# Token tiles interleaved over partitions, token loads in blocks of four, weight rows of a tile four rows apart

## The chip, the cores and the metric

The kernel runs on the 8 cores of one Trainium2 chip. Every core runs the same program on data of its own, and none waits for another. The metric is the device time of the slowest core in microseconds. Each core has TensorE (PE, with PEld for its weight loads), VectorE (DVE), ScalarE (ACT), GpSimd (POOL) and SyncE (SP), which here issues nearly all transfers; 16 DMA engines move the data from HBM to the core's SBUF.

## The reference

One encoder layer over 256 tokens of width 4096: windowed attention with a gate, then a per-layer embedding.

```python
h = rms_norm(x, norm_g[0])
u = h @ w_in                       # 4096 -> q 4096, k 1024, v 1024, z 4096
q, k, v, z = split(u)              # q and k are normed per head of 128
s = q.k * scale - slope * |t - s|  # masked where |t - s| > 128
pr = softmax(concat(s, sink))[..., :-1]
x = x + ((pr @ v) * silu(z)) @ w_out
gate = sigmoid(rms_norm(x, ple_norm_g[0]) @ w_gate)
out = x + (p[0] @ w_proj) * gate
```

## The kernel before

A core owns 64 of the 256 tokens and one half of the output's 2048 columns; cores 2g and 2g+1 share the tokens of group g. It computes keys and values for all tokens and the rest for its own. All products are of float32 data split into a high and a low part, so every weight that arrives is split on the core.

**Feature tiles.** The contraction over 4096 features goes in KT = 32 tiles of 128 features, one feature per partition. Tile kt holds the features 128·kt to 128·kt+127, partition q the feature 128·kt+q. Tokens lie in memory as `xT[kt]`, 128 rows of 256 tokens (1 KB); weights as `w_a[phase, kt]`, 128 rows of 1024 columns (4 KB), and `w_b[phase, kt]`, 128 rows of 1536 columns (6 KB). Each such tile is one contiguous stretch.

**Units.** The work is a list `UNITS` of 456 weight tiles, and every engine goes through it in this order. Phases 0 to 3 of the input projection take the units a and b of each of the 32 tiles; each phase covers a quarter of the heads, and its attention runs during the phase that follows. Then come `w_out` (128 units), `w_gate` and `w_proj`. The last eight gate units read 512 of the 1024 columns that a row of their block holds.

**The path of one unit.** SP loads it into the ring `raw_w` of 11264 columns (`raw(u)`, issued at L327). ACT casts it to the high part `w_hi` (`hi`, L420). DVE subtracts to get the low part `w_lo` (`lo`, L587), and counts `lo_done`, which both lets PE start and frees the room in `raw_w`. PE multiplies (L770, L771, L780 to L782) and counts `unit_done`, which frees the room in the rings `w_hi` and `w_lo` of 5120 columns. `ring()` works out for each unit its place and how many earlier units must be done before its load may start (`RAW_AFTER`); SP waits for that many `lo_done` just before L327. Eleven units of 1024 columns fit in `raw_w`, or the a and b of some 4.4 tiles.

**Tokens, in phase 0.** Before the load of a of tile kt, SP loads `xT[kt]` (L324) into one of eight slots (`x_st`, `X_RING`), four in `S` and four in `kvs`. From tile 8 on it first waits until the tile eight earlier is used: `x_lo`, `x_squared` and `x_kept`. ACT scales the tile by `g1` into the high part (`token_hi`, L424), DVE makes the low part (`token_lo`, L591 and L593) ahead of the unit's weights and counts `x_lo`; POOL copies the own tokens to `xo` (L348, `x_kept`), squares the tile (L350, L352, `x_squared`) and adds it up (L355). `g1` holds the norm's weights, one column per tile; it comes by a load that ACT issues at L528 and waits for.

**Adding x.** When unit kt = 8 of `w_out` is through, `add_x` adds the residual to the output's banks by 32 matmuls in four calls (L793): a tile's own tokens are multiplied by an identity matrix and land in 128 neighbouring columns of the bank.

```python
sp.dma_start(x_st(kt), xT[kt]).then_inc(x_in[kt % X_RING], 16)
...
sp.wait_ge(lo_done, RAW_AFTER[u])
sp.dma_start(raw(u), source(unit)).then_inc(raw_in[u % RAW_SEMS], 16)
```

Of the kernel before, what the change touches and what calls it, by code (L numbers as in the profile page):

```python
# [24 lines left out]
P = 128  # L25
# [29 lines left out]
X_RING = 8  # L55
# [66 lines left out]
def ring(cols):  # L122

    at, after, held, start = [], [], [], 0
    for u, unit in enumerate(UNITS):
        if start + unit.cols > cols:
            start = 0
        end = start + unit.cols
        under = [v for v in held if at[v] < end and start < at[v] + UNITS[v].cols]
        at.append(start)  # L130
        after.append(max([v + 1 for v in under] + after[-1:], default=0))
        held = [v for v in held if v not in under] + [u]
        start = end
    return at, after


RAW_AT, RAW_AFTER = ring(RAW_COLS)
W_AT, W_AFTER = ring(W_COLS)
RAW_SEMS = max(u - after for u, after in enumerate(RAW_AFTER)) + 1

# [5 lines left out]
def encoder_layer(nc, xT, w_a, w_b, w_out, w_gate, w_proj, pT, g1T, g2T, q_gT, k_gT, sink, key_pos, own_pos, out):  # L146
    ctx = ExitStack()
    with ctx:
# [3 lines left out]
        def sem(name):  # L152
            return ctx.enter_context(nc.semaphore(name))
# [43 lines left out]

        def x_st(kt):

            slot = kt % X_RING  # L200
            return S[:, slot, :] if slot < 4 else kvs[:, (slot - 4) // 2, (slot % 2) * SEQ:(slot % 2 + 1) * SEQ]
# [3 lines left out]
        g1, g2 = sb("g1", [P, KT]), sb("g2", [P, KT])  # L205
        qg, kg = sb("qg", [P, 1]), sb("kg", [P, 1])
# [17 lines left out]
        x_in = [sem(f"x_in{k}") for k in range(X_RING)]  # L224
        x_hi, x_lo, x_squared, x_kept = sem("x_hi"), sem("x_lo"), sem("x_squared"), sem("x_kept")
        own_squares, sums_ps, ms_ready, r_ready = sem("own_squares"), sem("sums_ps"), sem("ms_ready"), sem("r_ready")
        g1_in, vec_in, pos_in, p_in = sem("g1_in"), sem("vec_in"), sem("pos_in"), sem("p_in")
# [66 lines left out]
        @block.sync  # L294
        def _(sp):
            def source(unit):
                if unit.kind == "a":
                    return w_a[unit.part, unit.kt]
                if unit.kind == "b":
                    return w_b[unit.part, unit.kt]  # L300
                if unit.kind == "out":
                    return w_out[unit.part, unit.kt, unit.sub]
                if unit.kind == "proj":
                    return w_proj[unit.sub, unit.kt]
                if unit.part == 0:
                    return w_gate[unit.kt]
                block_of = w_gate[KT + (unit.part - 1) * KT // 2 + unit.kt // 2]
                return block_of[:, unit.kt % 2 * N:unit.kt % 2 * N + unit.cols]

            def store(piece):  # L310
                n = PIECE_NO[piece]
                _, lo, hi, col = piece
                sp.wait_ge(g_out, n + 1)
                sp.dma_start(out[:, col:col + hi - lo], gs[:, col:col + hi - lo]).then_inc(stored, 16)

            for u, unit in enumerate(UNITS):
                if unit.kind == "a" and unit.part == 0:
                    kt = unit.kt
                    if kt >= X_RING:

                        sp.wait_ge(x_lo, kt - X_RING + 1)
                        sp.wait_ge(x_squared, kt - X_RING + 1)
                        sp.wait_ge(x_kept, kt - X_RING + 1)
                    sp.dma_start(x_st(kt), xT[kt]).then_inc(x_in[kt % X_RING], 16)  # L324
                if RAW_AFTER[u] > 0:
                    sp.wait_ge(lo_done, RAW_AFTER[u])
                sp.dma_start(raw(u), source(unit)).then_inc(raw_in[u % RAW_SEMS], 16)  # L327
                if u == FIRST["gate", 1] + STORE_AFTER:
                    for piece in PIECES[0]:
                        store(piece)  # L330
            for piece in PIECES[1] + PIECES[2]:
                store(piece)
            sp.wait_ge(stored, 16 * len(PIECE_NO))
# [3 lines left out]
        def _(pool):  # L337
# [7 lines left out]
            for kt in range(KT):  # L345
                pool.wait_ge(x_in[kt % X_RING], 16 * (kt // X_RING + 1))
# [68 lines left out]
        def _(act):  # L415
            def hi(u):
                act.wait_ge(raw_in[u % RAW_SEMS], 16 * (u // RAW_SEMS + 1))
                if W_AFTER[u] > 0:
                    act.wait_ge(unit_done, W_AFTER[u])
                nc.scalar.activation(split(w_hi, u), raw(u), ACT.Copy).then_inc(hi_done, 1)  # L420

            def token_hi(kt):
                act.wait_ge(x_in[kt % X_RING], 16 * (kt // X_RING + 1))
                nc.scalar.activation(aT_top[:, kt, :], x_st(kt), ACT.Copy, scale=g1[:, kt:kt + 1])\  # L424
                  .then_inc(x_hi, 1)
# [102 lines left out]
            act.dma_start(g1[:, :], g1T).then_inc(g1_in, 16)  # L528
            act.wait_ge(g1_in, 16)
# [54 lines left out]
        def _(dve):  # L584
# [140 lines left out]
            dve.wait_ge(g1_in, 16)  # L725
# [41 lines left out]
        def _(pe):  # L767
# [19 lines left out]
            def add_x(part, sub):  # L787
# [3 lines left out]
                for b in range(2 * sub, 2 * sub + 2):  # L791
                    for k in range(N // P):
                        nc.tensor.matmul(ps[TOP, 4 * part + b, k * P:(k + 1) * P], xo[:, 16 * part + 4 * b + k, :], ident[:, :],  # L793
                                         start=False, stop=False)
# [125 lines left out]

            for u, unit in enumerate(UNITS):
# [89 lines left out]
```

## Time and profile before

| | us |
|---|---|
| median of 3 runs | 856.86 |
| lowest and highest | 852.98, 858.04 |
| profiled execution | 858.62 |
| its span on the slowest core (core 7) | 856.8 |
| spans of the other cores | 849.7 to 856.1 |
| busy on core 7: PE, DVE, ACT, POOL | 728.9, 715.5, 610.8, 246.8 |

The kernel reads 274.97 MB from HBM per core at a mean of 322 GB/s; 275.28 MB go through the queue that SP and ACT issue into, whose packets took 97.4% of the 16 engines' span. PE, DVE and ACT are each busy for most of the span, so the page alone does not tell which of them, or the transfers, the end hangs on. A span is shorter than its execution by what lies before the first and after the last instruction.

### The profile page before, as it was taken

How to read it: one execution, taken by the hardware profiler on the slowest of the kernel's cores; microseconds unless marked ns; L12 is line 12 of the kernel's file. 1: busy time of each engine (PE TensorE's matmuls, PEld its weight loads, DVE VectorE, ACT ScalarE, POOL GpSimd, SP SyncE). 2: the span in 40 equal slices, each digit the busy share in tenths (PEclk: the TensorE clock that was granted, in tenths of full speed). 3: DMA queues.
4: the chain of work that ended last, by engine and by line, in shares of the span. 5: the costliest groups of instructions: out<-in, count | busy, mean ns of one | idle time of the engine just before them, and what ended most of it. 6: DMA issues, size and time to landing. Idle time of an engine off the chain costs nothing.

```text
span 856.8 us, 8530 instructions; the slowest of 8 cores (849.7 to 856.8 us)
## 1 busy us (share of the span) xinstructions
PE 728.9 (85%) x2886; PEld 521.1 (61%) x2886; DVE 715.5 (84%) x686; ACT 610.8 (71%) x693; POOL 246.8 (29%) x189
## 2 busy tenths in 40 slices
PE   4877887899999899999899999887787787777687
PEld 3555555688777688777687777565464454444354
DVE  5989999978888878887978878979778788888786
ACT  4666667776776867776866776877866687767665
POOL 3656777154041064041072041062300000000310
PEclk9999999988899888899988899999999999999989
DMA  8999999999999999999999999999999999999993
GB/s 267 321 304 315 327 321 336 330 339 332 333 327 340 332 333 326 339 341 315 342 338 326 341 318 337 335 330 334 297 337 331 320 346 319 338 313 341 317 325 125
DMA packets 71868, 276.07 MB, mean 322 GB/s; under 512 B 8784, under 2 KB 13264, under 8 KB 71824
## 3 DMA queue, kind: packets, MB, share of 16 engines
q1 hardware_dynamic: 70672, 275.28, 97.4%
q10 hardware_dynamic: 1152, 0.24, 0.3%
q8 instruction: 23, 0.38, 0.2%
q14 instruction: 21, 0.17, 0.1%
HBM read 274.97 MB, written 0.52 MB: 322 GB/s over the span
## 4 chain that ended last, share of the span: by engine, by line
DMA 60%; DVE 24%; ACT 9%; PE 4%; issue 2%; SPq 0%; ACTq 0%; DVEq 0%
DMA raw_w<-in_w_b 38%; DVE w_lo L587 20%; DMA raw_w<-in_w_out 15%; ACT w_hi L420 8%; DMA raw_w<-in_w_gate 7%; PE ps L770 1%; PE ps L771 1%; DVE aT L591 1%; DVE qs L619 1%; PE ps L855 1%; PE ps L857 1%; PE ps L856 1%; DVE zs L624 0%; DVE over_aT L693 0%; DVE aT L593 0%
## 5 line engine op out<-in xcount | busy, mean ns | idle before, releaser
L587 DVE TENSOR_TENSOR w_lo<-raw_w,w_hi 128x1024 fp32r<-128x1024 f32 (+1 forms) x456 | 630.7, 1408 | 128.2 <-ACT w_hi L420 126.9
L420 ACT ACTIVATE w_hi<-raw_w 128x1024 fp32r<-128x1024 f32 (+1 forms) x456 | 529.0, 1170 | 230.3 <-DMA raw_w<-in_w_b 122.6
L770 PE MATMUL ps<-w_hi,aT 128*128 128x512 f32 x608 | 261.0, 429 | 37.7 <-DVE w_lo L587 30.4
L771 PE MATMUL ps<-w_lo,aT 128*128 128x512 f32 x608 | 250.0, 411 | 0.0
L770 PEld LDWEIGHTS ps<-w_hi,aT 128*128 128x128 f32 x608 | 122.1, 201 | 100.7 <-DVE w_lo L587 69.8
L770 PE MATMUL ps<-w_hi,goS 128*128 128x512 f32 x256 | 113.4, 443 | 42.8 <-DVE w_lo L587 40.0
L780 PE MATMUL ps<-w_hi,aT 128*128 128x512 f32 x256 | 109.6, 428 | 37.3 <-DVE w_lo L587 33.9
L771 PEld LDWEIGHTS ps<-w_lo,aT 128*128 128x128 f32 x608 | 122.4, 201 | 22.2
L782 PE MATMUL ps<-w_hi,aT 128*128 128x512 f32 x256 | 104.3, 407 | 0.0
L781 PE MATMUL ps<-w_lo,aT 128*128 128x512 f32 x256 | 104.1, 406 | 0.0
L770 PEld LDWEIGHTS ps<-w_hi,goS 128*128 128x128 f32 x256 | 48.9, 191 | 90.6 <-DVE w_lo L587 80.1
L771 PE MATMUL ps<-w_lo,goS 128*128 128x512 f32 x256 | 102.5, 401 | 0.0
L780 PEld LDWEIGHTS ps<-w_hi,aT 128*128 128x128 f32 x256 | 50.9, 199 | 66.0 <-issue 43.6
L782 PEld LDWEIGHTS ps<-w_hi,aT 128*128 128x128 f32 x256 | 50.8, 198 | 11.1
L781 PEld LDWEIGHTS ps<-w_lo,aT 128*128 128x128 f32 x256 | 51.2, 200 | 8.5
L771 PEld LDWEIGHTS ps<-w_lo,goS 128*128 128x128 f32 x256 | 49.4, 193 | 6.8
L355 POOL TENSOR_TENSOR over_P<-over_P 128x256 f32<-128x256 f32 x31 | 49.4, 1593 | 2.4
L390 POOL TENSOR_TENSOR zs<-zs,qs 128x512 f32<-128x512 f32 x4 | 5.2, 1298 | 147.3 <-ACT qs L483 147.3
L367 POOL TENSOR_TENSOR rstd<-ss,mhalf 128x8 f32<-128x8 f32 x4 | 6.6, 1662 | 113.7 <-DVE ss L642 113.7
L401 POOL TENSOR_TENSOR p_raw<-p_raw,mhalf 64x1 f32<-64x1 f32 x1 | 1.5, 1490 | 116.3 <-DVE p_raw L711 116.3
L398 POOL TENSOR_TENSOR goS<-kvs,goS 128x512 fp32r<-128x512 f32 x4 | 8.9, 2230 | 80.2 <-ACT goS L490 80.2
L394 POOL TENSOR_SCALAR zs<-zs,rinv 128x128 f32<-128x128 f32 x16 | 30.3, 1909 | 0.4
(128 smaller groups left out, 509.9 us busy)
## 6 DMA issues: line engine op xcount, KB each, us to landing
raw_w<-in_w_b SPq DMA_DIRECT2D x128, 768.0 KB, 12.5
raw_w<-in_w_a SPq DMA_DIRECT2D x128, 512.0 KB, 12.7
raw_w<-in_w_out SPq DMA_DIRECT2D x128, 512.0 KB, 14.7
raw_w<-in_w_gate SPq DMA_DIRECT2D x60, 512.0 KB, 15.2
S<-in_xT SPq DMA_DIRECT2D x16, 128.0 KB, 14.5
kvs<-in_xT SPq DMA_DIRECT2D x16, 128.0 KB, 14.1
raw_w<-in_w_proj SPq DMA_DIRECT2D x4, 512.0 KB, 15.0
raw_w<-in_w_gate SPq DMA_DIRECT2D x8, 256.0 KB, 12.9
```

The costliest lines, as they stand in the source:

```text
L355: pool.tensor_tensor(sq_sum, sq_sum, x_sq[:, kt % 2, :], ALU.add).then_inc(own_squares, 1)
L394: last = pool.tensor_scalar(zs[:, j, :], zs[:, j, :], rinv[:, j:j + 1], None, ALU.mult)
L398: pool.tensor_tensor(goS[:, p * HEADS:(p + 1) * HEADS, 1, :], go.rearrange("q (h t) -> q h t", t=OWN), goS[:, p * HEADS:(p + 1) * HEADS, 0 ...
L420: nc.scalar.activation(split(w_hi, u), raw(u), ACT.Copy).then_inc(hi_done, 1)
L587: nc.vector.tensor_tensor(split(w_lo, u), raw(u), split(w_hi, u).bitcast(F32), ALU.subtract).then_inc(lo_done, 1)
L591: nc.vector.scalar_tensor_tensor(aT_rest[:, kt, :], x_st(kt), g1[:, kt:kt + 1], aT_top[:, kt, :].bitcast(F32), ALU.mult, ALU.subtract)
L619: last = nc.vector.tensor_tensor(qs[hh * OWN:(hh + 1) * OWN], low_heads(2, hh, TOP), q_low[:, hh], ALU.add)
L770: nc.tensor.matmul(ps[:, bank, :], stationary, split(w_hi, u, col, N), start=first, stop=False)
L771: return nc.tensor.matmul(ps[:, bank, :], stationary, split(w_lo, u, col, N), start=False, stop=last)
L780: nc.tensor.matmul(ps[:, t, :], top, whi, start=kt == 0, stop=False)
L781: nc.tensor.matmul(ps[:, t, :], top, wlo, start=False, stop=False)
L782: nc.tensor.matmul(ps[:, t, :], rest, whi, start=False, stop=kt == KT - 1)
```

## The change

**Feature tiles.** Features are dealt to tiles in blocks of 512: with m = kt // 4 and i = kt % 4, partition q of tile kt holds feature 512·m + 4·q + i. The host's layout is as before; the kernel views its arrays in another way.

**Token loads.** The four tiles of a block lie side by side in a partition, so a block is one load of 512 KB in runs of 4 KB. Block 0 is still loaded as four tiles of 128 KB in runs of 1 KB (rows 4 KB apart), each with a semaphore of its own. Blocks alternate between `S` and `kvs`; a block is issued ahead of a of its first tile, and from block 2 on after the block two earlier is wholly used.

**Weight loads of a and b.** Still one load per unit and of the same size, but its 128 rows of 4 KB (6 KB) stand 16 KB (24 KB) apart in memory. Loads are grouped in `LOADS`, each group holding a single unit, so the rings are as before. `w_out`, `w_gate` and `w_proj` are unchanged.

**g1.** It is loaded as before, but into a scratch part of `zs`; four matmuls with every fourth column of the identity pick its rows apart, four DVE copies put them in place, and ACT and DVE wait for the last of these instead of the load.

**Adding x.** Each matmul of `add_x` writes every fourth column of its bank.

```diff
@@ -52,7 +52,8 @@
 RAW_COLS, W_COLS = 11264, 5120
-X_RING = 8
+X_BLOCK = 4
+X_BLOCKS = KT // X_BLOCK
 ATT_A, ATT_B = 6, 7
 PROJ_AT = 20
 LAST_SMALL = 8
@@ -119,24 +120,37 @@
 UNITS, FIRST = make_units()
-def ring(cols):
-    at, after, held, start = [], [], [], 0
-    for u, unit in enumerate(UNITS):
-        if start + unit.cols > cols:
+def make_loads():
+    return [(u,) for u in range(len(UNITS))]
+LOADS = make_loads()
+UNIT_ORDER = [(u,) for u in range(len(UNITS))]
+def ring(cols, groups):
+    at, after, held, start = {}, [], [], 0
+    for units in groups:
+        width = sum(UNITS[u].cols for u in units)
+        if start + width > cols:
             start = 0
-        end = start + unit.cols
-        under = [v for v in held if at[v] < end and start < at[v] + UNITS[v].cols]
-        at.append(start)
-        after.append(max([v + 1 for v in under] + after[-1:], default=0))
-        held = [v for v in held if v not in under] + [u]
-        start = end
+        end = start + width
+        under = [h for h in held if h[0] < end and start < h[1]]
+        after.append(max([h[2] + 1 for h in under] + after[-1:], default=0))
+        held = [h for h in held if h not in under] + [(start, end, max(units))]
+        for u in units:
+            at[u] = start
+            start += UNITS[u].cols
     return at, after
-RAW_AT, RAW_AFTER = ring(RAW_COLS)
-W_AT, W_AFTER = ring(W_COLS)
-RAW_SEMS = max(u - after for u, after in enumerate(RAW_AFTER)) + 1
+RAW_AT, RAW_AFTER = ring(RAW_COLS, LOADS)
+W_AT, W_AFTER = ring(W_COLS, UNIT_ORDER)
+LOAD_OF = {u: n for n, units in enumerate(LOADS) for u in units}
+RAW_SEMS = max(n - min(LOAD_OF[u] for u in range(after, len(UNITS))) for n, after in enumerate(RAW_AFTER)) + 1
 PIECES = {0: [(0, 0, N, 0), (1, 0, N, N)], 1: [(2, 0, N, 2 * N)],
@@ -195,14 +209,24 @@
         oT, go = kvs[:, 0, :], kvs[:, 1, :]
         z_low = S[0:OWN, :, :].rearrange("q j s -> q (j s)").rearrange("q (h j d) -> q h j d", h=2, d=HEAD_DIM)
+        def x_block(m):
+            return kvs[:, :, :].rearrange("q t c -> q (t c)") if m % 2 else S[:, :, :].rearrange("q j s -> q (j s)")
         def x_st(kt):
-            slot = kt % X_RING
-            return S[:, slot, :] if slot < 4 else kvs[:, (slot - 4) // 2, (slot % 2) * SEQ:(slot % 2 + 1) * SEQ]
+            return x_block(kt // X_BLOCK)[:, kt % X_BLOCK * SEQ:(kt % X_BLOCK + 1) * SEQ]
+        def x_here(engine, kt):
+            m = kt // X_BLOCK
+            if m == 0:
+                engine.wait_ge(x_first[kt], 16)
+            else:
+                engine.wait_ge(x_in[m % 2], 16 * ((m + m % 2) // 2))
         dist = sb("dist", [P, SEQ])
         ident, ones = sb("ident", [P, P]), sb("ones", [P, 1])
         g1, g2 = sb("g1", [P, KT]), sb("g2", [P, KT])
+        g1_rows = zs[:, 0, 0:KT]
         qg, kg = sb("qg", [P, 1]), sb("kg", [P, 1])
         slopes, nsink = sb("slopes", [P, PHASES * PAIRS]), sb("nsink", [P, PHASES * PAIRS])
         pos = sb("pos", [P, 1])
@@ -221,10 +245,12 @@
         raw_in = [sem(f"raw_in{k}") for k in range(RAW_SEMS)]
         hi_done, lo_done, unit_done = sem("hi_done"), sem("lo_done"), sem("unit_done")
-        x_in = [sem(f"x_in{k}") for k in range(X_RING)]
+        x_first = [sem(f"x_first{k}") for k in range(X_BLOCK)]
+        x_in = [sem("x_in_even"), sem("x_in_odd")]
         x_hi, x_lo, x_squared, x_kept = sem("x_hi"), sem("x_lo"), sem("x_squared"), sem("x_kept")
         own_squares, sums_ps, ms_ready, r_ready = sem("own_squares"), sem("sums_ps"), sem("ms_ready"), sem("r_ready")
-        g1_in, vec_in, pos_in, p_in = sem("g1_in"), sem("vec_in"), sem("pos_in"), sem("p_in")
+        g1_in, g1_picked, g1_ready = sem("g1_in"), sem("g1_picked"), sem("g1_ready")
+        vec_in, pos_in, p_in = sem("vec_in"), sem("pos_in"), sem("p_in")
         ident_zero, consts, nsink_ready = sem("ident_zero"), sem("consts"), sem("nsink_ready")
         slopes_ready = sem("slopes_ready")
         dist_step, p_hi, p_lo = sem("dist_step"), sem("p_hi"), sem("p_lo")
@@ -293,11 +319,13 @@
         @block.sync
         def _(sp):
-            def source(unit):
-                if unit.kind == "a":
-                    return w_a[unit.part, unit.kt]
-                if unit.kind == "b":
-                    return w_b[unit.part, unit.kt]
+            def source(unit, count):
+                if unit.kind in "ab":
+                    rows = (w_a if unit.kind == "a" else w_b)[unit.part].rearrange("k p c -> (k p) c")
+                    rows = rows.rearrange("(m q i) c -> m q i c", q=P, i=X_BLOCK)
+                    i = unit.kt % X_BLOCK
+                    return rows[unit.kt // X_BLOCK, :, i:i + count]
                 if unit.kind == "out":
                     return w_out[unit.part, unit.kt, unit.sub]
                 if unit.kind == "proj":
@@ -313,19 +341,31 @@
                 sp.wait_ge(g_out, n + 1)
                 sp.dma_start(out[:, col:col + hi - lo], gs[:, col:col + hi - lo]).then_inc(stored, 16)
-            for u, unit in enumerate(UNITS):
+            blocks = xT.rearrange("k p s -> (k p) s").rearrange("(m q i) s -> m q i s", q=P, i=X_BLOCK)
+            for n, units in enumerate(LOADS):
+                u = units[0]
+                unit = UNITS[u]
                 if unit.kind == "a" and unit.part == 0:
                     kt = unit.kt
-                    if kt >= X_RING:
-                        sp.wait_ge(x_lo, kt - X_RING + 1)
-                        sp.wait_ge(x_squared, kt - X_RING + 1)
-                        sp.wait_ge(x_kept, kt - X_RING + 1)
-                    sp.dma_start(x_st(kt), xT[kt]).then_inc(x_in[kt % X_RING], 16)
-                if RAW_AFTER[u] > 0:
-                    sp.wait_ge(lo_done, RAW_AFTER[u])
-                sp.dma_start(raw(u), source(unit)).then_inc(raw_in[u % RAW_SEMS], 16)
-                if u == FIRST["gate", 1] + STORE_AFTER:
+                    m = kt // X_BLOCK
+                    if m == 0:
+                        sp.dma_start(x_st(kt), blocks[0, :, kt]).then_inc(x_first[kt], 16)
+                    elif kt % X_BLOCK == 0:
+                        if m >= 2:
+                            sp.wait_ge(x_lo, X_BLOCK * (m - 1))
+                            sp.wait_ge(x_squared, X_BLOCK * (m - 1))
+                            sp.wait_ge(x_kept, X_BLOCK * (m - 1))
+                        sp.dma_start(x_block(m), blocks[m].rearrange("q i s -> q (i s)")).then_inc(x_in[m % 2], 16)
+                if RAW_AFTER[n] > 0:
+                    sp.wait_ge(lo_done, RAW_AFTER[n])
+                place = raw_w[:, RAW_AT[u]:RAW_AT[u] + len(units) * unit.cols]
+                data = source(unit, len(units))
+                if len(data.shape) == 3:
+                    place = place.rearrange("q (i c) -> q i c", i=len(units))
+                sp.dma_start(place, data).then_inc(raw_in[n % RAW_SEMS], 16)
+                if FIRST["gate", 1] + STORE_AFTER in units:
                     for piece in PIECES[0]:
                         store(piece)
             for piece in PIECES[1] + PIECES[2]:
@@ -343,7 +383,7 @@
             pool.memset(mhalf[:, :], -0.5).then_inc(consts, 1)
             for kt in range(KT):
-                pool.wait_ge(x_in[kt % X_RING], 16 * (kt // X_RING + 1))
+                x_here(pool, kt)
                 x_in_slot = x_st(kt)
                 pool.tensor_copy(xo[:, kt, :], x_in_slot[:, 0:OWN]).then_inc(x_kept, 1)
                 if kt == 0:
@@ -414,13 +454,14 @@
         @block.scalar
         def _(act):
             def hi(u):
-                act.wait_ge(raw_in[u % RAW_SEMS], 16 * (u // RAW_SEMS + 1))
+                n = LOAD_OF[u]
+                act.wait_ge(raw_in[n % RAW_SEMS], 16 * (n // RAW_SEMS + 1))
                 if W_AFTER[u] > 0:
                     act.wait_ge(unit_done, W_AFTER[u])
                 nc.scalar.activation(split(w_hi, u), raw(u), ACT.Copy).then_inc(hi_done, 1)
             def token_hi(kt):
-                act.wait_ge(x_in[kt % X_RING], 16 * (kt // X_RING + 1))
+                x_here(act, kt)
                 nc.scalar.activation(aT_top[:, kt, :], x_st(kt), ACT.Copy, scale=g1[:, kt:kt + 1])\
                   .then_inc(x_hi, 1)
@@ -525,8 +566,8 @@
                 part = gs[:, col:col + hi_ - lo]
                 nc.scalar.activation(part, part, ACT.Sigmoid, scale=r1).then_inc(g_sig, 1)
-            act.dma_start(g1[:, :], g1T).then_inc(g1_in, 16)
-            act.wait_ge(g1_in, 16)
+            act.dma_start(g1_rows, g1T).then_inc(g1_in, 16)
+            act.wait_ge(g1_ready, 1)
             def small_load(n):
                 if n == 0:
@@ -722,7 +763,15 @@
                 for hh in range(2):
                     last = nc.vector.memset(slopes[hh * OWN:(hh + 1) * OWN, j:j + 1], 2.0 ** (-8.0 * (2 * j + hh + 1) / N_HEADS))
             last.then_inc(slopes_ready, 1)
-            dve.wait_ge(g1_in, 16)
+            dve.wait_ge(g1_picked, 1)
+            per_block = P // X_BLOCK
+            for s in range(X_BLOCK):
+                last = nc.vector.tensor_copy(
+                    g1[s * per_block:(s + 1) * per_block, :].rearrange("q (m i) -> q m i", i=X_BLOCK),
+                    ps[0:per_block, ATT_A, 0:X_BLOCK * KT].rearrange("q (i m s) -> q m i s", i=X_BLOCK, s=X_BLOCK)[:, :, :, s])
+            last.then_inc(g1_ready, 1)
+            dve.wait_ge(g1_ready, 1)
             for u, unit in enumerate(UNITS):
                 if unit.kind == "a" and unit.part == 0:
                     token_lo(unit.kt)
@@ -789,8 +838,9 @@
                 pe.wait_ge(x_kept, KT)
                 pe.wait_ge(consts, 3)
                 for b in range(2 * sub, 2 * sub + 2):
-                    for k in range(N // P):
-                        nc.tensor.matmul(ps[TOP, 4 * part + b, k * P:(k + 1) * P], xo[:, 16 * part + 4 * b + k, :], ident[:, :],
+                    columns = ps[TOP, 4 * part + b, :].rearrange("t (q i) -> t i q", i=X_BLOCK)
+                    for k in range(X_BLOCK):
+                        nc.tensor.matmul(columns[:, k], xo[:, 16 * part + 4 * b + k, :], ident[:, :],
                                          start=False, stop=False)
             def products(u, unit):
@@ -918,6 +968,13 @@
                     last = nc.tensor.transpose(ps[:, 2 * c, j * OWN:(j + 1) * OWN], x1[:, k * P:(k + 1) * P], ident[0:OWN, 0:OWN])
                 last.then_inc(x1_tp, 1)
+            pe.wait_ge(consts, 1)
+            pe.wait_ge(g1_in, 16)
+            for i in range(X_BLOCK):
+                last = nc.tensor.matmul(ps[0:P // X_BLOCK, ATT_A, i * KT:(i + 1) * KT],
+                                        ident[:, :].rearrange("q (t i) -> q i t", i=X_BLOCK)[:, i], g1_rows,
+                                        start=True, stop=True)
+            last.then_inc(g1_picked, 1)
             for u, unit in enumerate(UNITS):
                 products(u, unit)
                 p, i = phase_of(u)
```

## Rows read from the trace of the kernel before

**Rows 1.** The page: span, busy time and share, 40 slices, ACT's weight cast

```profile
span 856.8 us, 8530 instructions; the slowest of 8 cores (849.7 to 856.8 us)
...
PE 728.9 (85%) x2886; PEld 521.1 (61%) x2886; DVE 715.5 (84%) x686; ACT 610.8 (71%) x693; POOL 246.8 (29%) x189
...
DMA  8999999999999999999999999999999999999993
GB/s 267 321 304 315 327 321 336 330 339 332 333 327 340 332 333 326 339 341 315 342 338 326 341 318 337 335 330 334 297 337 331 320 346 319 338 313 341 317 325 125
...
L420 ACT ACTIVATE w_hi<-raw_w 128x1024 fp32r<-128x1024 f32 (+1 forms) x456 | 529.0, 1170 | 230.3 <-DMA raw_w<-in_w_b 122.6
```

**Rows 2.** The waits of SP's queue: us in total, times, longest

```profile
SPq L327 <- DVE w_lo L587: 645.5, 437, 5.0
```

**Rows 3.** The DMA issues: queue, count, KB each, median us to landing

```profile
raw_w<-in_w_b SPq DMA_DIRECT2D x128, 768.0 KB, 12.5
raw_w<-in_w_a SPq DMA_DIRECT2D x128, 512.0 KB, 12.7
...
raw_w<-in_w_gate SPq DMA_DIRECT2D x60, 512.0 KB, 15.2
...
raw_w<-in_w_gate SPq DMA_DIRECT2D x8, 256.0 KB, 12.9
...
g<-in_g1T ACTq DMA_DIRECT2D x1, 16.0 KB, 3.2
```

**Rows 4.** Windows of core 7: us, busy PE PEld DVE ACT POOL, clock, DMA, GB/s

```profile
21.00:150.00 129.00, 103.80 (x394) 72.28 (x393) 120.45 (x119) 83.94 (x87) 89.21 (x86) 0.97 0.99 321
168.00:540.00 372.00, 353.56 (x1455) 276.98 (x1453) 307.42 (x260) 273.36 (x302) 104.10 (x57) 0.91 1.00 333
540.00:842.00 302.00, 237.19 (x907) 148.26 (x906) 250.16 (x234) 222.61 (x263) 42.21 (x26) 0.97 1.00 327
```

**Rows 5.** Lines in phase 0, core 7: busy us, mean ns, idle before, releaser

```profile
L587 DVE TENSOR_TENSOR w_lo<-raw_w,w_hi 128x1536 fp32r<-128x1536 f32 x29 | 58.9, 2032 | 9.0 <-ACT w_hi L420 9.0
...
L355 POOL TENSOR_TENSOR over_P<-over_P 128x256 f32<-128x256 f32 x29 | 46.4, 1599 | 2.3
...
L352 POOL TENSOR_TENSOR over_P<-kvs 128x256 f32<-128x256 f32 x16 | 17.0, 1064 | 0.0
```

**Rows 6.** Windows of core 0, columns as in rows 4

```profile
21.00:150.00 129.00, 103.55 (x396) 70.13 (x395) 121.36 (x120) 82.99 (x86) 89.36 (x84) 1.00 0.99 322
168.00:540.00 372.00, 365.00 (x1458) 303.27 (x1457) 306.17 (x257) 277.26 (x303) 98.24 (x57) 0.82 1.00 333
```

**Rows 7.** Waits of core 0 in phases 1 to 3

```profile
ACT w_hi L420 <- PE ps L771: 89.5, 144, 2.9
```

**Rows 8.** Waits of core 7 in phases 1 to 3

```profile
ACT w_hi L420 <- DMA raw_w<-in_w_b: 83.0, 74, 2.2
```

**Rows 9.** Window of core 6, columns as in rows 4

```profile
21.00:150.00 129.00, 105.12 (x396) 69.69 (x395) 120.19 (x119) 85.24 (x87) 103.59 (x88) 1.00 0.99 328
```

**Rows 10.** Window of core 7, columns as in rows 4

```profile
40.00:60.00 20.00, 15.09 (x55) 10.54 (x54) 16.09 (x17) 12.39 (x13) 12.64 (x13) 0.91 0.97 297
```

**Rows 11.** Timeline of ACT at the start: start us, duration us

```profile
0.73 0.41 ACTq L528 DMA_DIRECT2D g<-in_g1T  x1
...
3.79 1.28 ACT L424 ACT_TABLE_LOAD   x1 [3.79 <-DMA S<-in_xT]
...
5.09 0.51 ACT L424 ACTIVATE aT<-S,g 128x256 fp32r<-128x256 f32 x1
...
7.98 1.06 ACT L420 ACTIVATE w_hi<-raw_w 128x1024 fp32r<-128x1024 f32 x1 [2.38 <-DMA raw_w<-in_w_a]
...
9.95 1.48 ACT L420 ACTIVATE w_hi<-raw_w 128x1536 fp32r<-128x1536 f32 x1 [0.92 <-DMA raw_w<-in_w_b]
```

**Rows 12.** The instructions of L793: duration ns min/median/max

```profile
L793 PE MATMUL ps<-ident,xo x64: 272/273/323, 560.3 to 706.2; 128*64 128x128 f32 x64
```

**Rows 13.** DVE's small instructions in phases 1 to 3, core 7, as in rows 5

```profile
L639 DVE TENSOR_SCALAR ss<-ss,k_eps 128x2 f32<-128x2 f32 x6 | 1.1, 222 | 0.0
```

## Prediction

> **What bounds the kernel.** I read the page first, then the waits, then the windows stage by stage. The slices of the page [rows 1] show the DMA engines busy at nine tenths or more from the second slice to the last but one, while PE, DVE and ACT are at 85, 84 and 71%. A busy share alone does not say which engine sets the pace, so the waits come next: SP waits 645.5 us for DVE to free room in the ring `raw_w` [rows 2], and ACT's weight cast has 230.3 us of idle time before it, more than half of it ended by a load of `w_b` alone [rows 1]. Both ends of the ring wait; between them stands the queue of loads, 12.5 to 15.2 us from issue to landing [rows 3], some 4 MB at the rate below. The queue never runs dry, so bytes per second set the end. The windows give the rate [rows 4]: 333 GB/s on core 7 in phases 1 to 3 of the input projection at a DMA share of 1.00, but 321 in phase 0 (21 to 150 us), which loads the tokens beside the weights, and 327 after the projection.
>
> Two engines stand close behind. In phase 0 DVE is busy 120.45 of 129 us [rows 4], with 9.0 us idle before the wide weight subtraction [rows 5]; so if the DMA got faster there, DVE would end the gain after 129 − 120.45 = 8.5 us. In phases 1 to 3 core 0, with a span of 856.1 us almost as slow as core 7, has PE busy 365.00 of 372 us at a granted clock of 0.82, which lies between the two levels of 1.2 and 2.4 GHz [rows 6], and its ACT waits 89.5 us for PE [rows 7], where core 7's waits 83.0 us for loads of `w_b` [rows 8]. Loads and PE thus finish together on core 0: a gain of rate in phases 1 to 3 would be lost there, while one in phase 0, where PE is busy 103.55 of 129 us, passes through as an earlier start.
>
> **What the change removes.** 28 of the 32 token loads of 128 KB become seven of 512 KB, whose runs are 4 KB per partition where they were 1 KB; the first four tiles stay at 1 KB. The bytes are the same, so the gain can only be what short runs cost. No view prices a run by itself; phase 0 against phases 1 to 3 does. Upper end: the whole shortfall of core 7, 129 × (1 − 321/333) = 4.6 us. Core 6 runs phase 0 at 328 GB/s [rows 9]: 129 × (1 − 328/333) = 1.9 us. Part of core 7's shortfall lies in 40 to 60 us, 297 GB/s at a share of 0.97 [rows 10], the stretch of ACT's small loads, which stay. Lower end: 0, if the shortfall has nothing to do with run length. I take the mean of the two cores, 3.3 us, and 28/32 of it: **−2.9 us**. SP issues 21 DMAs fewer, but it spends most of its time waiting for room anyway [rows 2]: 0.
>
> **What it adds.** *Waits for the token ring.* Block m waits until block m−2 is used up: x_lo, x_squared and x_kept at 4(m−1). SP comes to that wait behind the load of b of tile 4m−1, which by the ring's arithmetic already waited for lo_done up to tile 4m−5 (m = 2: eight units, tiles 0 to 3); DVE splits a tile's tokens before its weights, so x_lo has passed. POOL's square and sum take 1.06 + 1.60 us a tile [rows 5] and its copy less than the square, at most 3.7 us, 15 for a block, against 17 us in which four tiles arrive, and it starts when the block lands, four tiles ahead. Cost 0. Were POOL late, all later weights of phase 0 would stand behind it on SP.
>
> *Lumps.* A block takes 0.524 MB / 333 GB/s = 1.6 us of DMA at once where 0.4 us came with each tile, so every fourth weight tile lands 1.2 us later than evenly and three come quicker. A tile is 1.442 MB with its tokens, 4.3 us; DVE needs about 120.45/28.5 = 4.2 us for one. The jitter is small against the 12.5 us that stand in the queue: 0. Uncovered it would be 7 × 1.2 = 8 us.
>
> *The start.* g1 is loaded in its old layout into `zs`, picked apart by four matmuls (eight records, as the 32 of the adding of x have 64) and copied by DVE in four pieces, before ACT's first scaling. Today g1 lands at about 0.73 + 3.2 = 3.9 us [rows 3, 11]. Add at most 8 × 0.27 us [rows 12] and four small DVE instructions at 0.22 us [rows 13], 3.1 us, then ACT's table load 1.28 and scaling 0.51: done at 8.8 us, where it ends at 5.6 now. But ACT sits idle until tile 0's weights land at 7.98 us, and b lands at 9.95 [rows 11]. The first cast is at most 0.8 us late and ends before b is there; I count 0, at most 1 us. The queue is full then and holds 384 KB more than before.
>
> *Strided output of the adding of x.* The 32 matmuls at L793 write every fourth column. Today they hold PE 64 × 0.273 us overlapped, at most 17.5 us [rows 12], in a stage where PE idles 302 − 237.19 = 65 us [rows 4]. At equal time 0; at twice the time 17.5 us more in four lumps of 4.4 us, less than the 15 us of loads that stand ahead: 0 on the path.
>
> *Weight rows four apart.* This is the large unknown. Each load of a and b, 128 of 512 KB and 128 of 768 KB [rows 3], 167.8 MB of the 276, read one contiguous stretch; now its runs of 4 or 6 KB stand 16 or 24 KB apart. Runs per load, bytes and partitions stay. At 333 GB/s these loads take 504 us, so each per cent of rate is 5.0 us. The trace has one kind of load with gaps, the last eight of the gate: 2 KB runs 4 KB apart, 256 KB, landing in 12.9 us where the whole ones of 512 KB take 15.2 [rows 3]. With others queued ahead that shows no gross loss, at a quarter of the new pitch. Lower bound: 333 GB/s rises to the 346 of the best slice [rows 1], 504 × (1 − 333/346) = −19 us, less where PE holds core 0 back. Upper bound: all at the worst rate of a full queue, 297 [rows 10]: 565 − 504 = +61 us. I take 0, by the gate's row, the only one that has gaps, and keep both ends for the range.
>
> The Trainium skill ("DMA: Bandwidth & Descriptors", Latency and other measured facts) speaks against the change here: copies of 128-partition tiles lost rate when rows stood a large power of two apart, 207 GB/s at 512 KiB against 214 in full, and half of it at 4 MiB. The trace has no load at such a pitch. If 16 KB already cost that 3%, an estimate by that page is +16 us and a time near 870.
>
> **Sum.** −2.9 + 0 = −3 us against the profiled execution, 858.6 us (its span of 856.8 and 1.8 around it): 855.6. That execution is 1.8 us above the median of the runs, 856.86, so the median should come to 853.9; I say **854 us**. One per cent, 8.6 us, is about what a measurement of this kernel can tell from no change.
>
> **Rivals.** *A, the spaced rows slow the reading of HBM* (slower). Place: the a and b loads of all four phases. For it: 60% of the bytes are touched, and cores 0 and 7 draw the same 333 GB/s there, though one waits for PE and the other for loads [rows 4, 6 to 8], as if the memory and not the core set it; its access order is what changes. Against it: the gate's last loads, and the wholly contiguous loads after 540 us, which run no faster (327). It reaches 1% slower from a rate lower by (8.6 + 2.9)/5.0 = 2.3%; at 4% it is +20 − 3 = +17 us, 871. *B, no gain*: phase 0's shortfall comes from DVE's 93% or the small loads and not from run length: 857. *C, more than the sum*: phase 0's whole shortfall goes and the spaced rows read 1.5% faster: −4.6 − 7.5 = −12 us, 845. PE on core 0 leaves it little room. *D, the change does not do what it says*: if the 4 KB runs still moved in pieces of 1 KB, the time would be B's.
>
> **Chances.** Forecast (−1 to −6 us) 0.45; B with D 0.19; A from 1% up 0.28, half of it above 875; C 0.08, half of it below 848. Leaving out the outer halves of A (0.14) and C (0.04) gives 848 to 875; the forecast's own range is 851 to 856. Faster by over 1% is C, 0.08; slower by over 1% is A, 0.28; within it the rest, 0.64.
>
> **What would show it.** Right: phase 0 at 325 to 333 GB/s on core 7, phases 1 to 3 still at 333 but some 3 us earlier; ACT's first cast between 7.9 and 9 us; next to no wait of SP for DVE's token split or POOL. A shows as fewer GB/s in all of phases 1 to 3 at a DMA share of 1.00, longer landings of `in_w_a` and `in_w_b` and more ACT waits for them, with the stage after 540 us still at 327. Lumps that matter would show a DMA share under 0.97 in phase 0. The prediction is wrong first of all if the rate of phases 1 to 3 moves by more than 2%.

## The result: 4.1% slower

| | before | changed |
|---|---|---|
| median of the runs, us | 855.44 | 891.85 |
| lowest and highest | 852.98, 858.04 | 891.22, 893.59 |
| ratio, 95% interval | | 1.0409 [1.0353, 1.0465] |
| profiled execution | 858.62 | 891.22 |
| span of its slowest core | 856.8 (core 7) | 889.4 (core 4) |
| mean span of the 8 cores | 852.8 | 872.5 |

In some executions the cores of one die end over 1% later at a lower granted clock; the medians here keep these and the ratios leave them out, and the profiled one of the changed kernel counts among them, though those that do not took just as long, 887.71 to 891.95 us.

The forecast was 854 us, with a range of 848 to 875. The page of the changed kernel, to be held against [rows 1], shows where the time went:

```profile
span 889.4 us, 8512 instructions; the slowest of 8 cores (853.6 to 889.4 us)
...
DMA  8999999999999999999999999999999999999993
GB/s 196 329 329 311 296 317 313 278 297 304 300 306 304 303 314 310 305 324 309 313 310 329 304 293 325 339 327 338 322 344 327 340 328 339 331 335 333 336 338 123
```

The DMA engines are as busy as before, and move less: slices 8 to 17 hold 278 to 314 GB/s, where they held 326 to 340 before. From slice 26 on (from 556 us; the last load of b is issued at 558 us), the rate is back at 322 to 344. The windows of core 4, with the columns of [rows 4]:

```profile
0.00:21.00 21.00, 8.37 (x32) 6.04 (x33) 10.75 (x46) 7.68 (x8) 5.50 (x15) 1.00 0.85 187
21.00:150.00 129.00, 100.72 (x370) 69.00 (x368) 105.89 (x111) 77.22 (x80) 78.73 (x82) 0.94 1.00 314
150.00:168.00 18.00, 14.10 (x55) 10.22 (x56) 15.45 (x15) 12.56 (x13) 9.70 (x10) 0.98 0.93 291
168.00:540.00 372.00, 339.73 (x1345) 266.87 (x1344) 288.65 (x247) 256.97 (x294) 93.22 (x57) 0.87 0.99 308
540.00:842.00 302.00, 245.40 (x958) 159.29 (x956) 254.97 (x238) 226.50 (x266) 34.80 (x22) 0.97 1.00 333
```

Core 7 before, in the first 21 us and between phases 0 and 1:

```profile
0.00:21.00 21.00, 9.39 (x30) 7.06 (x31) 11.60 (x44) 10.28 (x11) 7.27 (x18) 1.00 0.84 264
150.00:168.00 18.00, 14.94 (x65) 10.91 (x64) 17.07 (x19) 13.91 (x22) 4.06 (x4) 1.00 1.00 325
```

Taken as missing bytes at 333 GB/s, the start costs 21 × (264 − 187)/333 = 4.9 us, phase 0 129 × (321 − 314)/333 = 2.7 us, the 18 us behind it 18 × (325 − 291)/333 = 1.8 us and the 372 us of phases 1 to 3 372 × (333 − 308)/333 = 27.9 us; after 540 us 302 × (333 − 327)/333 = 5.4 us come back. That is 32 of the 32.6 us between the spans. No tokens are loaded in phases 1 to 3, so the bulk is lost where only weights come in. The DMA issues name the loads, to be held against [rows 3]:

```profile
raw_w<-in_w_b SPq DMA_DIRECT2D x128, 768.0 KB, 13.8
raw_w<-in_w_a SPq DMA_DIRECT2D x128, 512.0 KB, 14.1
raw_w<-in_w_out SPq DMA_DIRECT2D x128, 512.0 KB, 14.2
```

Loads of a take 1.4 us longer from issue to landing (12.7 before), those of b 1.3 us. The waits of core 4 in phases 1 to 3:

```profile
ACT w_hi L461 <- DMA raw_w<-in_w_b: 63.9, 53, 2.9
...
ACT w_hi L461 <- DMA raw_w<-in_w_a: 29.9, 28, 2.5
...
ACT w_hi L461 <- PE ps L820: 18.1, 32, 2.9
```

The wait for b is to be held against [rows 8]; the other two were these, on core 7 before:

```profile
ACT w_hi L420 <- DMA raw_w<-in_w_a: 9.3, 22, 1.2
...
ACT w_hi L420 <- PE ps L771: 3.6, 6, 1.7
```

ACT's waits for a have tripled, and those for loads as a whole changed little, 93.8 us against 92.3, though fewer weights arrive in the 372 us. The waits for PE grew as well, from 3.6 to 18.1 us; core 0 before waited 89.5 us for PE [rows 7] and still drew 333 GB/s [rows 6], so such a wait does not by itself lower the rate. And the cores have come apart (spans and granted clock of all cores of the changed kernel):

```profile
core 0: 860.5 us, clock 0.959
core 1: 877.8 us, clock 0.959
core 2: 871.1 us, clock 0.960
core 3: 853.6 us, clock 0.961
core 4: 889.4 us, clock 0.925
core 5: 877.2 us, clock 0.920
core 6: 883.8 us, clock 0.918
core 7: 866.6 us, clock 0.917
```

Core 3 holds 334 GB/s in phases 1 to 3, core 4 has 308:

```profile
168.00:540.00 372.00, 346.24 (x1466) 272.06 (x1465) 308.75 (x262) 273.85 (x307) 109.64 (x58) 0.95 0.99 334
```

In each pair of cores that share tokens, one ends 12 to 17 us after the other, where it was 4 to 7 us before. The mean span grew by 20 us, the slowest by 33: some two fifths of the slowest core's loss is unevenness.

### The profile page after: what moved, and what is told of

It is laid out like the page before. It is cut to its first block, busy times and chain, and to the rows that moved or that the text cites. A ratio compares the mean times of both kernels' runs of the same rounds, so it can differ in the third digit from the quotient of the medians.

```text
span 889.4 us, 8512 instructions; the slowest of 8 cores (853.6 to 889.4 us)
## 1 busy us (share of the span) xinstructions
PE 744.9 (84%) x2894; PEld 532.8 (60%) x2894; DVE 714.6 (80%) x690; ACT 609.7 (69%) x693; POOL 232.6 (26%) x189
## 4 chain that ended last, share of the span: by engine, by line
DMA 58%; DVE 18%; PE 12%; ACT 9%; issue 2%; SPq 0%; ACTq 0%; DVEq 0%
DMA raw_w<-in_w_b 38%; DVE w_lo L628 14%; DMA raw_w<-in_w_out 12%; DMA raw_w<-in_w_gate 8%; ACT w_hi L461 8%; PE ps L819 4%; PE ps L820 3%; PE ps L829 1%; PE ps L831 1%; PE ps L830 1%; DVE qs L660 1%; PE ps L905 1%; PE ps L907 1%; PE ps L906 1%; DVE zs L665 0%
## 5 line engine op out<-in xcount | busy, mean ns | idle before, releaser
L819 PE MATMUL ps<-w_hi,aT 128*128 128x512 f32 x608 | 263.4, 433 | 59.0 <-DVE w_lo L628 52.1
L820 PE MATMUL ps<-w_lo,aT 128*128 128x512 f32 x608 | 252.9, 416 | 0.0
L819 PEld LDWEIGHTS ps<-w_hi,aT 128*128 128x128 f32 x608 | 123.8, 204 | 122.0 <-DVE w_lo L628 90.8
L829 PE MATMUL ps<-w_hi,aT 128*128 128x512 f32 x256 | 113.3, 443 | 33.8 <-DVE w_lo L628 30.0
L820 PEld LDWEIGHTS ps<-w_lo,aT 128*128 128x128 f32 x608 | 124.2, 204 | 22.7
L831 PE MATMUL ps<-w_hi,aT 128*128 128x512 f32 x256 | 107.3, 419 | 0.0
L830 PE MATMUL ps<-w_lo,aT 128*128 128x512 f32 x256 | 107.1, 418 | 0.0
L829 PEld LDWEIGHTS ps<-w_hi,aT 128*128 128x128 f32 x256 | 52.7, 206 | 66.2 <-issue 41.2
L831 PEld LDWEIGHTS ps<-w_hi,aT 128*128 128x128 f32 x256 | 52.7, 206 | 11.7
L830 PEld LDWEIGHTS ps<-w_lo,aT 128*128 128x128 f32 x256 | 53.1, 207 | 8.4
L395 POOL TENSOR_TENSOR over_P<-over_P 128x256 f32<-128x256 f32 x31 | 41.1, 1324 | 2.4
L434 POOL TENSOR_SCALAR zs<-zs,rinv 128x128 f32<-128x128 f32 x16 | 28.4, 1786 | 0.4
```

The source lines that it names most:

```text
L395: pool.tensor_tensor(sq_sum, sq_sum, x_sq[:, kt % 2, :], ALU.add).then_inc(own_squares, 1)
L434: last = pool.tensor_scalar(zs[:, j, :], zs[:, j, :], rinv[:, j:j + 1], None, ALU.mult)
L819: nc.tensor.matmul(ps[:, bank, :], stationary, split(w_hi, u, col, N), start=first, stop=False)
L820: return nc.tensor.matmul(ps[:, bank, :], stationary, split(w_lo, u, col, N), start=False, stop=last)
L829: nc.tensor.matmul(ps[:, t, :], top, whi, start=kt == 0, stop=False)
L830: nc.tensor.matmul(ps[:, t, :], top, wlo, start=False, stop=False)
```

## The experiments

Ratios are to the kernel before, timed beside each; brackets are 95% intervals. Edits are shown in short, by their main lines. "Contiguous" means that the host lays a tile's rows one behind the other again.

### Undoing the spacing in the changed kernel

```diff
-                    return rows[unit.kt // X_BLOCK, :, i:i + count]
+                    return (w_a if unit.kind == "a" else w_b)[unit.part, unit.kt]   # host: rows in tile order
```

> The changed kernel with everything but the spacing: the host lays the weight rows of a tile one behind the other again, in the interleaved order, so a and b are read in one stretch each; token blocks, g1 and the adding of x stay as changed. Theory 1 (the rows of a, 16 KB apart, read slowly): all of the loss goes, 333 GB/s in phases 1 to 3, 850 to 856 us. Theory 2 (any gap costs, a and b alike): the same, 850 to 856. Theory 3 (token blocks, the later start or the strided output cost): stays near 885 to 892.

Measured: 853.16 us, ratio 0.998 [0.9964, 0.9995]. The whole loss goes, and a gain of 0.2% is left; theory 3 falls. So the token blocks, the later g1 and the strided adding of x cost nothing by themselves, and the spaced rows are needed for the loss. Windows of its slowest core, and its issues:

```profile
21.00:150.00 129.00, 104.26 (x399) 72.18 (x398) 119.45 (x119) 81.99 (x86) 97.55 (x86) 0.99 0.98 326
168.00:540.00 372.00, 340.62 (x1453) 256.32 (x1452) 308.19 (x261) 274.56 (x303) 103.92 (x57) 1.00 1.00 334
```

```profile
raw_w<-in_w_b SPq DMA_DIRECT2D x128, 768.0 KB, 12.4
raw_w<-in_w_a SPq DMA_DIRECT2D x128, 512.0 KB, 12.7
```

334 GB/s in phases 1 to 3 again, and 326 in phase 0 where core 7 before had 321.

Only a contiguous, then only b:

> The changed kernel with only the rows of a one behind the other again; b stays at 24 KB. Theory 1: 850 to 857 us, like the version with both. Theory 2: b carries 60 per cent of the spaced bytes, so some 875 us. Theory 3: stays at 885 to 892.

> The changed kernel with only the rows of b one behind the other again; a stays 16 KB apart. If a costs the same as in the kernel before (1.3 per cent): 864 to 868 us. If a costs more beside the other parts of the change: 875 or more.

Measured: 863.73 us, 1.0100 [1.0072, 1.0128], and 882.44 us, 1.0299 [1.0233, 1.0365]. Against the version with both contiguous, b's spacing costs 1.010/0.998 = 1.2% and a's 1.030/0.998 = 3.2%, though a has 40% of the spaced bytes. Theory 1, a alone, and theory 2, by bytes, are both wrong. The slowest core with only a spaced, in phases 1 to 3:

```profile
168.00:540.00 372.00, 325.84 (x1366) 247.44 (x1367) 293.01 (x251) 259.53 (x295) 97.99 (x57) 0.97 0.99 314
```

It has 314 GB/s at a granted clock of 0.97, while core 0 before had 333 at 0.82 [rows 6]: the clock is not what lowers the rate.

### The spacing alone, in the kernel before

```diff
-                    return w_a[unit.part, unit.kt]
+                    return w_a[unit.part, unit.kt // 4, :, unit.kt % 4 * A_COLS:(unit.kt % 4 + 1) * A_COLS]
-            "w_a": _np.stack(w_a),
+            "w_a": laid(_np.stack([spaced(w, 4, 0) for w in w_a])),   # four tiles' rows side by side
```

> The kernel before with one thing changed: the host interleaves four tiles of a, so a load of a reads 128 runs of 4 KB that stand 16 KB apart; tokens, g1 and b as before. Theory 1: the whole loss of the change and a little more, 888 to 896 us, about 308 GB/s in phases 1 to 3. Theory 2: 40 per cent of it, some 870 us. Theory 3: 855 us.

> The kernel before with one thing changed: b is read in 128 runs of 6 KB that stand 24 KB apart; a as before. Theory 1: no change, 852 to 858 us. Theory 2: 60 per cent of the loss, some 878 us. Theory 3: 855 us.

> The kernel before with both kinds of weight rows spaced as in the changed kernel (a 16 KB, b 24 KB apart) and tokens, g1 and the adding of x as before. Alone they cost 1.3 and 0.8 per cent. Theory 6 (two spaced loads that are under way at once, on the two cores that share a memory, hinder each other more than a spaced one hinders a contiguous one): the whole loss of the change and the token blocks' small gain on top, 888 to 897 us. Theory 7 (something else of the change costs about 2 per cent when weights are spaced): the sum of the parts, 870 to 876.

| rows spaced | us | ratio |
|---|---|---|
| a, 16 KB | 868.76 | 1.0134 [1.0091, 1.0176] |
| b, 24 KB | 862.32 | 1.0084 [1.0058, 1.0110] |
| both | 873.36 | 1.0219 [1.0193, 1.0245] |

Spacing alone slows the kernel, with the loads' sizes, runs and number unchanged (70672 packets on the queue before, and with both spaced). Both together cost the sum of the two, so theory 7 holds and theory 6 falls: half of the change's 4.1% is still missing.

### Which pitch costs

The same edit with two, eight or sixteen tiles side by side, or with unused data behind every four rows.

> The kernel before with only two tiles of a interleaved, so the runs of 4 KB stand 8 KB apart. Theory 4: a smaller loss than at 16 KB, 856 to 862 us. Theory 5: as at 16 KB, 866 to 870.

> The kernel before with a read as in before_a_16k, but with 4 KB of unused data behind every four rows, so the runs of 4 KB stand 20 KB apart. Theory 4 (a pitch that is a power of two makes the 16 engines meet in the same part of the memory): the loss goes, 853 to 858 us. Theory 5 (any gap costs, as each run starts anew): as at 16 KB, 866 to 870.

> The kernel before with the rows of a 24 KB apart (8 KB unused behind every four). If 24 KB is a costly pitch in itself, as b's loss says: 858 to 866 us. If only 8 and 16 KB are: 852 to 856.

> The kernel before with eight tiles of a interleaved, so the runs of 4 KB stand 32 KB apart. Theory 4: a larger loss than at 16 KB, 875 us or more. Theory 5: as at 16 KB, 866 to 870.

> The kernel before with sixteen tiles of a interleaved, the rows 64 KB apart. If the loss ends with growing pitch (20 and 32 KB lost nothing or little): 852 to 857 us. If powers of two alternate with the memory's own layout: 860 or more.

> The kernel before with b read as in before_b_24k, but with 8 KB unused behind every four rows, so the runs of 6 KB stand 32 KB apart, a power of two. Theory 4: clearly slower than at 24 KB, 870 to 885 us. Theory 5: as at 24 KB, 860 to 864.

| rows of | KB apart | us | ratio |
|---|---|---|---|
| a (4 KB runs) | 8 | 870.65 | 1.0181 [1.0117, 1.0244] |
| a | 16 | 868.76 | 1.0134 [1.0091, 1.0176] |
| a | 20 | 853.41 | 0.9998 [0.9973, 1.0022] |
| a | 24 | 865.46 | 1.0127 [1.0094, 1.0160] |
| a | 32 | 855.95 | 1.0029 [1.0005, 1.0054] |
| a | 64 | 858.85 | 1.0045 [1.0023, 1.0066] |
| b (6 KB runs) | 24 | 862.32 | 1.0084 [1.0058, 1.0110] |
| b | 32 | 855.22 | 1.0021 [0.9998, 1.0044] |

Phases 1 to 3 on the slowest core, a at 8 KB and then at 20 KB:

```profile
168.00:540.00 372.00, 351.34 (x1400) 280.97 (x1399) 296.85 (x253) 264.82 (x298) 95.33 (x57) 0.85 0.99 319
```

```profile
168.00:540.00 372.00, 363.70 (x1458) 298.78 (x1457) 308.48 (x261) 275.16 (x303) 106.41 (x57) 0.83 1.00 335
```

A gap as such costs nothing: at 20 KB the rate is 335. Nor is it that a larger power of two is worse: 8 KB costs no less than 16 (the intervals overlap), and 32 and 64 cost little (at 64 KB 858.85 us lie between the two expectations). Theory 4 misses at 8 and 32 KB, theory 5 at 20 and 32, so both fall. What is shown is a price that depends on the pitch and does not grow with it; what in the memory makes 8, 16 and 24 KB costly is open. Only 16, 20 and 24 KB of a, and 24 and 32 KB of b, differ in the pitch alone; at 8, 32 and 64 KB another number of tiles lies side by side, so the place of successive loads changes too, and no run separates the two.

The Trainium skill ("DMA: Bandwidth & Descriptors", Latency and other measured facts) reports that adding 4 KiB to a pitch of 4 MiB restored the full rate; 16 KB and 20 KB here differ by just that, and the loss went too. It reports a loss at 512 KiB, 207 GB/s against 214; here 8 KB already costs 1.8%, and for these loads the measurement decides.

The changed kernel with such data added, a at 20 KB and b at 32 KB:

> The changed kernel with unused data behind every four rows, so the rows of a stand 20 KB and those of b 32 KB apart; all else as changed. If pitch alone decides, the loss goes: 850 to 856 us, like the version with contiguous tiles. If spaced loads hinder each other at any pitch: 865 or more.

Measured: 856.27 us, just above the range expected, 1.0022 [1.0004, 1.0039]. With harmless pitches the changed kernel is within 0.4% of the kernel before, and its slowest core holds 334 GB/s in phases 1 to 3 again.

### What adds the other two per cent

Beside spaced rows one part of the change costs extra. Four candidates, each taken out of the changed kernel (tokens by tile, the first four contiguous again with the rest; g1 straight to its place; a plain view of the same weight rows; the first four token tiles contiguous), and one put into the kernel before:

```diff
-                        sp.dma_start(x_block(m), blocks[m].rearrange("q i s -> q (i s)")).then_inc(x_in[m % 2], 16)
+                    sp.dma_start(x_st(kt), xT[kt]).then_inc(x_in[kt % (2 * X_BLOCK)], 16)   # after_x_tiles
...
-            act.dma_start(g1_rows, g1T).then_inc(g1_in, 16)
+            act.dma_start(g1[:, :], g1T).then_inc(g1_in, 16)                # after_g1_direct
...
-                    return rows[unit.kt // X_BLOCK, :, i:i + count]
+                    return rows[unit.kt // X_BLOCK, :, i]                   # after_plain_view
...
-                        sp.dma_start(x_st(kt), blocks[0, :, kt]).then_inc(x_first[kt], 16)
+                        sp.dma_start(x_st(kt), xT[kt]).then_inc(x_first[kt], 16)   # after_first_contig
...
-                    sp.dma_start(x_st(kt), xT[kt]).then_inc(x_in[kt % X_RING], 16)
+                    sp.dma_start(x_st(kt), first_x[:, kt] if kt < 4 else xT[kt]).then_inc(x_in[kt % X_RING], 16)   # before_first_spaced
```

> The changed kernel, weights spaced, but tokens loaded tile by tile in runs of 1 KB from a contiguous tile, as in the kernel before (the host lays them so). Theory 8 (the token blocks cost the other 2 per cent beside spaced rows): 870 to 876 us. Theory 9 (the later start through g1): stays at 888 to 894. Theory 10 (the view): stays.

> The changed kernel, but g1 comes from the host in the interleaved order and is loaded straight into its place; no matmuls and no copies at the start. Theory 9: 870 to 876 us. Theories 8 and 10: 887 to 894.

> The changed kernel with the weight loads written as two-dimensional views of the same addresses (row, column) in place of (row, one tile, column). Theory 10: 870 to 876 us. Theories 8 and 9: 887 to 894.

> The changed kernel with one thing undone: the first four token tiles are laid one behind the other by the host, so their 1 KB runs are contiguous; the seven blocks of 512 KB and all spaced weight rows stay. Theory 11 (the spaced first tiles let the two cores of a memory start in step, and they stay so): 870 to 878 us, first 21 us at some 230 GB/s. Theory 12 (the blocks of 512 KB do it): 885 to 894, first 21 us at some 198.

> The kernel before with the weight rows of a and b spaced, as in before_a_16k_b_24k, and beside that the first four token tiles interleaved, so their 1 KB runs stand 4 KB apart; the other 28 tiles as before. Theory 11: 885 to 894 us. Theory 12: 871 to 877.

| | us | ratio |
|---|---|---|
| changed, tokens tile by tile | 875.87 | 1.0237 [1.0206, 1.0269] |
| changed, g1 direct | 890.90 | 1.0429 [1.0393, 1.0466] |
| changed, plain view | 892.89 | 1.0428 [1.0388, 1.0469] |
| changed, first four token tiles contiguous | 883.18 | 1.0390 [1.0351, 1.0429] |
| before, a and b spaced | 873.36 | 1.0219 [1.0193, 1.0245] |
| before, a and b spaced, first four token tiles too | 881.44 | 1.0326 [1.0281, 1.0371] |

Neither g1 nor the view matters. Taking the token loads back ends the extra, so theory 8 holds. But neither theory 11 nor theory 12 is enough: 883.18 and 881.44 us lie between their ranges in both runs. Spaced first tiles alone add 1% to the spaced kernel, and blocks without them still leave 3.9%, not to be told apart from the 4.1% with both. Windows of the version with tokens by tile, slowest core:

```profile
0.00:21.00 21.00, 9.55 (x36) 6.76 (x36) 11.52 (x46) 8.15 (x9) 7.05 (x16) 1.00 0.86 209
21.00:150.00 129.00, 100.97 (x373) 69.50 (x372) 112.83 (x112) 81.07 (x85) 79.52 (x82) 0.96 1.00 317
168.00:540.00 372.00, 343.48 (x1401) 268.71 (x1402) 295.42 (x252) 263.26 (x297) 97.16 (x57) 0.91 0.99 317
```

It has 317 GB/s in phases 1 to 3, and the changed kernel 308 (328 and 320 on the mean of the eight cores; 317 and 313 with g1 direct and with the plain view), though all issue the same loads there. Something that the token loads set up early lasts to the end of phase 3.

One reading is that loads with costly pitches hinder one another most when neighbouring cores are in step, and that the changed token loads keep them in step. In the first 21 us cores 0 and 1 of the version by tile run at 258 and 209 GB/s, those of the changed kernel at 220 and 181. This reading is argued, not shown: each core's trace counts from its own start, and no run set the cores apart on purpose. The rate at the start does not carry the loss by itself. With only the first four tiles contiguous, cores 0 and 1 start as in the version by tile (first two lines), yet core 1 then holds 313 GB/s and the kernel takes 883.18 us:

```profile
0.00:21.00 21.00, 9.22 (x36) 6.63 (x36) 12.64 (x47) 8.73 (x9) 8.87 (x16) 1.00 0.91 257
0.00:21.00 21.00, 9.02 (x35) 6.47 (x36) 11.73 (x46) 8.35 (x9) 8.03 (x16) 1.00 0.86 207
168.00:540.00 372.00, 332.71 (x1362) 257.67 (x1361) 290.94 (x251) 259.22 (x295) 97.62 (x57) 0.93 0.99 313
```

And the kernel before with spaced weights and first tiles starts as slowly as the changed kernel, at 197 GB/s on the mean of the eight cores, but holds 325 in phases 1 to 3 where the changed one holds 320. What carries the extra loss is open.

## Why the prediction was wrong

**What bounds the kernel: held.** The rate of the loads set the end: it fell, at nearly the same DMA share, and the end moved with it.

**Token runs of 4 KB, −2.9 us: right in sign, a little large.** With contiguous rows, and all else as changed, the ratio is 0.998, about −1.7 us [−3.1, −0.4]. Phase 0 then holds 326 to 334 GB/s on the eight cores, where it held 321 to 329. Rival B, no gain, is just excluded. Rival D is settled by the packets, before and changed:

```profile
DMA packets 71868, 276.07 MB, mean 322 GB/s; under 512 B 8784, under 2 KB 13264, under 8 KB 71824
DMA packets 68844, 276.07 MB, mean 310 GB/s; under 512 B 8448, under 2 KB 9344, under 8 KB 68800
```

From 512 B to 2 KB there are 896 packets in place of 4480, fewer by 28 × 128 = 3584: the 1 KB runs of 28 tiles are gone.

**Waits for the token ring, 0: held.** SP's waits in the changed kernel:

```profile
SPq L367 <- DVE w_lo L628: 692.9, 435, 7.5
...
SPq L360 <- DVE aT L634: 1.7, 3, 0.7
```

Ahead of the loads of token blocks (L360) it waits 1.7 us in three waits, none over 0.7 us.

**The start through g1, 0 to 1 us: held, with its reading changed.** ACT's timeline, to be held against [rows 11]:

```profile
7.85 0.51 ACT L465 ACTIVATE aT<-S,g 128x256 fp32r<-128x256 f32 x1 [0.63 <-DVE g L770]
10.12 1.06 ACT L461 ACTIVATE w_hi<-raw_w 128x1024 fp32r<-128x1024 f32 x1 [1.76 <-DMA raw_w<-in_w_a]
13.25 1.48 ACT L461 ACTIVATE w_hi<-raw_w 128x1536 fp32r<-128x1536 f32 x1 [2.08 <-DMA raw_w<-in_w_b]
```

g1 is in place 0.63 us after ACT is ready for it, but the first weights now land at 10.12 us instead of 7.98, later than the 9 us forecast, and ACT still waits for them. With contiguous weight rows that cast starts at 7.18 us (core 2), and with g1 loaded directly it still starts at 9.58 us (core 0), so the delay is not g1's.

**Strided adding of x, 0: held, at equal time.** [rows 12] had 272, 273 and 323 ns, and a group of 16 records takes 1.96 us, before (second line) and changed (third):

```profile
L843 PE MATMUL ps<-ident,xo x64: 272/273/324, 602.0 to 746.3; 128*64 128x128 f32 x64
...
563.34 1.96 PE L793 MATMUL ps<-ident,xo 128*64 128x128 f32 x16
...
605.00 1.96 PE L843 MATMUL ps<-ident,xo 128*64 128x128 f32 x16
```

**Lumps of 512 KB, 0: held only beside contiguous rows.** With spaced rows, taking the blocks and the spaced first tiles out is worth 1.0409/1.0237 = 1.7%. That the shape of the token loads and the spacing of the weights could act on each other was in none of the steps.

**Weight rows four apart, 0: this is the step that failed.** I took 0 from the gate's last loads [rows 3], "the only one that has gaps". They stand 4 KB apart, and the pitch series shows that one pitch says nothing of another: 20 KB costs 0, 8 KB 1.8%. In place of 0, the spacing of a and b measured +18.7 us in the kernel before (873.36 us against 854.71), and beside the changed token loads some 37 us (ratio 1.0409 against 0.998).

Rival A was the case that came, at 0.28, in its place: all of phases 1 to 3 at a DMA share of 0.99, longer landings, the last stage not slowed. Of its signs, more waits of ACT for loads came for a alone. Its price was put at 4% of rate and +17 us. The mean of the eight cores did fall by 4%, from 334 to 320 GB/s, but core 4 lost 25 of 333, 7.5%. The price was too small for two reasons: it counted one steady rate for all cores, and it left out what the token loads add. The upper bound of the term, +61 us, would have held the result; the range stopped at 875 because the outer half of A was left out of it.

## What to carry to other kernels

When a kernel lives on the rate of its loads, a new stride in memory is a change to the bound, even if run length, bytes and number of transfers stay. Price it by a test of that very pitch: neighbouring pitches differed by 1 to 2%, and padding of 4 KB behind 16 KB took the loss away. A layout that the host can make contiguous gave the small gain of the long token runs without the loss (853.16 us, ratio 0.998, the one version here whose interval lies below the kernel before).

## What was not expected

- Spaced rows made the cores uneven: spans of 853.6 to 889.4 us, against 849.7 to 856.8 before, with the same program on every core.
- At 32 and 64 KB the loss of a is 0.3 and 0.5%, at 8 KB 1.8%: the pitch nearest to contiguous costs no less than 16 or 24 KB.
- Token loads of the first 150 us changed the rate of weight loads for the next 370 us, but only when those are spaced (308 against 317 GB/s on the slowest cores); with contiguous rows and the same token loads the rate is 334.
